# Moving routing weights into the store of the expert results, and combining with a 0/1 matrix in six open banks

## The edit

The 0/1 matrix `PT` is transposed to `Pj` in place of the weighted `CT`. `CT` becomes one sum over the token tiles; two matmuls with ones sum it over the partitions, and VectorE copies that to `slot_weight`, the weight of each sorted slot. `put` multiplies by it. Behind the experts ScalarE rounds each half-block to `yj_high`, VectorE subtracts for `yj_low`, and for each of five blocks of sorted pairs twelve rounded matmuls add the high and the low part to six banks (three tiles, two halves), which are all finished by the last block. The order on VectorE and ScalarE changes with that: the four pieces of the gate's weights stand between the half-blocks, and the loads of the flag `crowded` stand before the last four experts.

```diff
@@ -210,20 +210,22 @@
         PT = rounded("permutation", 61440, [P, TILES, PAIRS])

         x_parts = rounded("x_parts", 0, [P, 5, D])
-        CT = at(69120, [P, TILES, PAIRS])
+        CT = at(69120, [P, PAIRS])
         YsT = at(61440, [P, KD, SORTED])
         p_tm = at(84992, [P, TILES, PLE])
         xg = at(88064, [P, 2, KD * WIN])
         weighted = at(88064, [P, PAIRS])
         iota = at(92160, [P, PAIRS])
-        Pj = at(0, [P, 5, T])
+        Pj = rounded("Pj", 0, [P, 5, T])
+        slot_weight = at(92160, [P, SORTED])
         pe_s = at(10240, [P, TILES, D])
         pT = at(22528, [P, 2, T])
         sig, gg, hh = (at(25088 + 512 * i, [P, P]) for i in range(3))
         hT = at(8448, [P, P])
         y_s = at(6400, [P, 512])

-        Yj = at(38912, [P, 5, D])
+        yj_high = rounded("yj_high", 38912, [P, 5, D])
+        yj_low = rounded_in_ring("yj_low", 0, [P, 2, D])
         x2 = at(61440, [P, TILES, D])

         x2_high = rounded("x2_high", 73728, [P, KD, T + ROWS[2]])
@@ -351,8 +353,8 @@

         PAIR_BANKS = (4, 5, 6, 2, 3)

-        def yt_out(copy, g):
-            return copy(Yj[:, g // 2, 512 * (g % 2):512 * (g % 2 + 1)], bank[g % 6][:, :])
+        def half_of(g):
+            return slice(512 * (g % 2), 512 * (g % 2 + 1))

         block = ctx.enter_context(nc.Block())

@@ -756,23 +758,22 @@
                 four_experts(i * 4 + 5)
             for j in range(5):
                 embedding_out(j)
+            act.wait_ge(starts_set, 1)
+            crowded = act.value_load(flag[0:1, 0:1], min_val=0, max_val=1)
             four_experts(EARLY + 1)
             hidden_out(main, EXPERTS)
             result_out(main, EXPERTS)
-            act.wait_ge(starts_set, 1)
-            crowded = act.value_load(flag[0:1, 0:1], min_val=0, max_val=1)
             with act.If(crowded > 0):
                 with act.Fori(0, EXPERTS * WINDOWS) as n:
                     gate_sigmoid(over, n + 1, bank[0])
                     hidden_out(over, n + 1)
                     result_out(over, n + 1)

-            for g in range(1, 10, 2):
+            for g in range(10):
                 act.wait_ge(yt_ps, g + 1)
-                yt_out(nc.scalar.copy, g).then_inc(yt_a, 1)
-
-            for c in range(4):
-                high_piece(gw_high, c, U_GATE)
+                nc.scalar.copy(yj_high[:, g // 2, half_of(g)], bank[6 + g % 2][:, :]).then_inc(yt_a, 1)
+                if g % 2 == 1 and g < 8:
+                    high_piece(gw_high, g // 2, U_GATE)

             def high_columns(t):

@@ -1160,10 +1161,16 @@

             for t in range(TILES):
                 r = ROWS[t]
-                V.tensor_scalar(CT[0:r, t, :], iota[0:r, :], pos1[0:r, t:t + 1], c1[0:r, t:t + 1], ALU.is_equal, ALU.mult)
-                link(V.tensor_scalar(weighted[0:r, :], iota[0:r, :], pos2[0:r, t:t + 1], c2[0:r, t:t + 1], ALU.is_equal, ALU.mult))
-                V.tensor_tensor(CT[0:r, t, :], CT[0:r, t, :], weighted[0:r, :], ALU.add).then_inc(ct_set, 1)
-                dve.wait_ge(ct_set, t + 1)
+                for pos, c in ((pos1, c1), (pos2, c2)):
+                    if t == 0 and pos is pos1:
+                        link(V.tensor_scalar(CT[:, :], iota[:, :], pos[:, 0:1], c[:, 0:1], ALU.is_equal, ALU.mult))
+                        continue
+                    link(V.tensor_scalar(weighted[0:r, :], iota[0:r, :], pos[0:r, t:t + 1], c[0:r, t:t + 1], ALU.is_equal, ALU.mult))
+                    last = V.tensor_tensor(CT[0:r, :], CT[0:r, :], weighted[0:r, :], ALU.add)
+                    if t < 2 or pos is pos1:
+                        link(last)
+            last.then_inc(ct_set, 1)
+            dve.wait_ge(ct_set, 1)


             def pick(b, place, done):
@@ -1180,8 +1187,9 @@
             def put(q, n, b, place):

                 dve.wait_ge(q["yt"], n)
-                V.tensor_copy(YsT[:, :, bass.ds(place, WIN)].rearrange("p (d c) n -> p c d n", d=2),
-                              b[:, :].rearrange("p (c d n) -> p c d n", c=4, d=2)).then_inc(q["out"], 1)
+                V.tensor_tensor(YsT[:, :, bass.ds(place, WIN)].rearrange("p (d c) n -> p c d n", d=2),
+                                b[:, :].rearrange("p (c d n) -> p c d n", c=4, d=2),
+                                slot_weight[:, bass.ds(place, WIN)].unsqueeze(1).unsqueeze(1).to_broadcast([P, 4, 2, WIN]), ALU.mult).then_inc(q["out"], 1)
                 dve.wait_ge(q["out"], n)

             dve.wait_ge(pads_set, 1)
@@ -1193,6 +1201,12 @@
                 dve.wait_ge(ga_ps, 16 + n + 1)
                 V.tensor_copy(Pj[:, n, :], bank[PAIR_BANKS[n]][:, 0:T]).then_inc(pj_set, 1)
             pick(1, dve.value_load(start_i[0:1, 0, 1:2], min_val=0, max_val=PAIRS), main["xg"])
+            V.memset(slot_weight[:, PAIRS:SORTED], 0.0)
+            for hf in range(2):
+                dve.wait_ge(ct_set, 2 + hf)
+                last = V.tensor_copy(slot_weight[:, 320 * hf:320 * (hf + 1)], bank[6 + hf][:, 0:320])
+            link(last)
+
             def four_experts(first, place):


@@ -1209,11 +1223,9 @@
             four_experts(1, [None] + [place(e) for e in range(6)])
             with dve.Fori(0, EARLY // 4 - 1) as i:
                 four_experts(i * 4 + 5, [place(i * 4 + (3 + j)) for j in range(7)])
+            crowded = dve.value_load(flag[0:1, 0:1], min_val=0, max_val=1)
             four_experts(EARLY + 1, [place(e) for e in range(EARLY - 1, EXPERTS)])
             put(main, EXPERTS, bank[4 + 1], place(EXPERTS - 1))
-
-
-            crowded = dve.value_load(flag[0:1, 0:1], min_val=0, max_val=1)
             with dve.If(crowded > 0):
                 with dve.Fori(0, EXPERTS) as e:
                     for w in range(WINDOWS):
@@ -1224,16 +1236,11 @@
                         put(over, n, bank[4], place)
             V.memset(scratch[:, 2:3], 0.0).then_inc(moe_done, 1)

-            for g in range(0, 10, 2):
-                dve.wait_ge(yt_ps, g + 1)
-                yt_out(V.tensor_copy, g).then_inc(yt_v, 1)
-            dve.wait_ge(late_here, 80)
             def combined(j):

-                dve.wait_ge(cm_ps, j + 1)
-                for t, p, c in halves(j):
-                    last = V.scalar_tensor_tensor(x2[0:ROWS[t], t, c], x1[0:ROWS[t], t, c], ALPHA, bank[6 + j % 2][p, :], ALU.mult, ALU.add)
-                last.then_inc(cm_used, 1)
+                dve.wait_ge(cm_ps, 4 + j + 1)
+                t, c = j // 2, half_of(j)
+                V.scalar_tensor_tensor(x2[0:ROWS[t], t, c], x1[0:ROWS[t], t, c], ALPHA, bank[j][0:ROWS[t], :], ALU.mult, ALU.add).then_inc(cm_used, 1)

             def low_gate(c):
                 low_piece(gw_low, gw_high, c, U_GATE, Z_JOBS + 2 * KD + 4)
@@ -1247,21 +1254,26 @@
                     V.tensor_tensor(dst, four(bank[2 * t + g], ROWS[t]), x2_high[:, c, P * t:P * t + ROWS[t]].bitcast(F32), ALU.subtract).then_inc(x2t_v, 1)

             def norm2(t):
-                dve.wait_ge(cm_used, min(2 * t + 2, 5))
+                dve.wait_ge(cm_used, 2 * t + 2)
                 layer_norm(x2, t, ln2[:, 0:D], ln2[:, D:2 * D], TILES + t + 1, x2_set)

-            low_gate(0)
-            low_gate(1)
+            for g in range(10):
+                dve.wait_ge(yt_a, g + 1)
+                if g >= 4:
+                    dve.wait_ge(cm_ps, g // 2 - 1)
+                V.tensor_tensor(yj_low[:, g // 2 % 2, half_of(g)], bank[6 + g % 2][:, :], yj_high[:, g // 2, half_of(g)].bitcast(F32), ALU.subtract).then_inc(yt_v, 1)
+                if g % 2 == 1 and g < 8:
+                    low_gate(g // 2)
+            dve.wait_ge(late_here, 80)
             combined(0)
-            low_gate(2)
             combined(1)
             norm2(0)
             combined(2)
-            low_gate(3)
             combined(3)
             low_columns(0)
+            norm2(1)
             combined(4)
-            norm2(1)
+            combined(5)

             def gates(j):

@@ -1618,14 +1630,13 @@
                 gather(j, (4,), 2).then_inc(ga_ps, 1)

             pe.wait_ge(starts_set, 1)
-            pe.wait_ge(ct_set, TILES)
             pe.wait_ge(ga_out, 12)
             for n in range(5):
                 if n == 3:
                     pe.wait_ge(ga_out, 16)
                 for t in range(TILES):
                     r = ROWS[t]
-                    last = nc.tensor.transpose(bank[PAIR_BANKS[n]][:, P * t:P * t + r], CT[0:r, t, P * n:P * (n + 1)], ident[0:r, 0:r])
+                    last = nc.tensor.transpose(bank[PAIR_BANKS[n]][:, P * t:P * t + r], PT[0:r, t, P * n:P * (n + 1)].bitcast(F32), ident[0:r, 0:r])
                 last.then_inc(ga_ps, 1)


@@ -1672,6 +1683,11 @@
                             (lambda: turn_hidden(main, first + (j - 1))) if behind[j] > 0 else None)
                     if behind[j] > 1:
                         turn_result(main, first + (j - 2), bank[4 + j % 2])
+                    if behind[j] == 0:
+                        pe.wait_ge(ct_set, 1)
+                        pe.wait_ge(pj_set, 5)
```

(60 more changed lines are left out.)

## What the kernel has to compute

```python
# hier_moe: one group of 8 experts and the 2 best experts of it for each token
comb = g_w[:, None, None] * oh_g[:, :, None] * w_e[:, None, :]     # routing weights
for g in range(4):
    h = silu(einsum('nd,edf->nef', xt, w_gate[g])) * einsum('nd,edf->nef', xt, w_up[g])
    y = y + einsum('nef,efd->nd', h * comb[:, g, :, None], w_down[g])
...
x2 = layer_norm(ALPHA * x1 + moe, ln2_g, ln2_b)
gate = sigmoid(x2 @ w_ple_gate + b_ple_gate)
x3 = layer_norm(ALPHA * x2 + gate * (p_emb @ w_ple), ln3_g, ln3_b)
```

## The kernel as it stood

| | us |
|---|---|
| median of three runs (lowest to highest) | 623.49 (622.39 to 624.87) |
| the profiled execution's own time | 621.98 |
| its span in the trace | 620.3 |
| TensorE busy | 539.6 |
| VectorE busy | 296.7 |
| ScalarE busy | 216.8 |
| mean granted TensorE clock | 0.945 |

### Its profile

The page is one execution under the profiler, slowest core; times in us unless marked ns, Lnnn a source line. Parts: engine busy times, 40 slices in busy tenths (PEclk is TensorE's granted clock), DMA queues, the critical chain, the costliest instruction groups (busy, mean ns, idle before and its releaser), DMA issues.

```text
span 620.3 us, 9483 instructions
## 1 busy us (share of the span) xinstructions
PE 539.6 (87%) x3616; PEld 390.4 (63%) x3616; DVE 296.7 (48%) x605; ACT 216.8 (35%) x372; POOL 63.2 (10%) x89
## 2 busy tenths in 40 slices
PE   3999799999988979739997979798987999799990
PEld 2999688888978977639554535444444544364770
DVE  3443876563698675688321212212122212257866
ACT  4434778875652250323211111111111121161432
POOL 2100003320455200030000000000000000000121
PEclk9899989999999989857999989898999899989996
DMA  8995247754319400690399999999999999800001
GB/s 279 366 334 186 72 117 231 240 187 171 125 33 319 171 2 0 250 418 10 144 408 417 416 418 417 418 419 417 418 417 418 416 418 324 307 2 0 2 34 51
DMA packets 51643, 151.86 MB, mean 245 GB/s; under 512 B 3088, under 2 KB 27861, under 8 KB 43280
## 3 DMA queue, kind: packets, MB, share of 16 engines
q1 hardware_dynamic: 47058, 137.72, 58.1%
q0 software_dynamic: 3728, 12.08, 6.0%
q10 hardware_dynamic: 822, 1.59, 0.7%
HBM read 148.59 MB, written 2.90 MB: 244 GB/s over the span
## 4 chain that ended last, share of the span: by engine, by line
PE 74%; DVE 12%; DVEq 5%; issue 5%; ACT 2%; DMA 1%; POOL 0%; POOLq 0%; SPq 0%; ACTq 0%
PE bank L1639 17%; PE bank L1363 15%; PE bank L1342 8%; PE bank L1654 8%; DVEq L1207 5%; PE bank L1544 5%; PE bank L1748 4%; PE bank L1661 3%; PE bank L1604 2%; PE bank L1321 2%; PE bank L1702 1%; PE bank L1647 1%; DVE arena L971 1%; PE bank L1417 1%; PE bank L1736 1%
## 5 line engine op out<-in xcount | busy, mean ns | idle before, releaser
L1639 PE MATMUL bank<-ring,arena 128*64 128x256 f32 x1024 | 128.3, 395 | 0.0
L1639 PEld LDWEIGHTS bank<-ring,arena 128*64 128x64 f32 x1024 | 72.8, 141 | 51.0 <-issue 20.5
L1183 DVE COPY arena<-bank 128x512 f32 x32 | 22.2, 692 | 144.3 <-PE bank L1661 144.3
L1363 PE MATMUL bank<-x_high,w_high 128*128 128x320 f32 x256 | 82.5, 322 | 2.7 <-DVE w_low L838 2.7
L1363 PE MATMUL bank<-x_low,w_high 128*128 128x320 f32 x256 | 80.3, 313 | 0.0
L1363 PE MATMUL bank<-x_high,w_low 128*128 128x320 f32 x256 | 80.1, 313 | 0.0
L1654 PE MATMUL bank<-ring,arena 128*64 128x512 f32 x256 | 62.1, 606 | 0.0
L838 DVE TENSOR_TENSOR w_low<-ring,w_high 128x1024 fp32r<-128x1024 f32 x32 | 39.9, 1253 | 31.4 <-ACT w_high L557 31.4
L1363 PEld LDWEIGHTS bank<-x_high,w_high 128*128 128x128 f32 x256 | 49.2, 192 | 3.3 <-issue 3.1
L1363 PEld LDWEIGHTS bank<-x_low,w_high 128*128 128x128 f32 x256 | 49.3, 193 | 0.1
L1363 PEld LDWEIGHTS bank<-x_high,w_low 128*128 128x128 f32 x256 | 49.1, 192 | 0.0
(11 more groups left out here) (284 smaller groups left out, 919.8 us busy)
## 6 DMA issues: line engine op xcount, KB each, us to landing
ring<-in_w_gate_dram SPq DMA_DIRECT2D x32, 1024.0 KB, 12.2
ring<-in_w_up_dram SPq DMA_DIRECT2D x32, 1024.0 KB, 13.3
ring<-in_w_down_dram SPq DMA_DIRECT2D x32, 1024.0 KB, 10.6
ring<-in_w_in_dram SPq DMA_DIRECT2D x16, 1024.0 KB, 10.3
arena<-in_cache_k_dram POOLq DMA_DIRECT2D x16, 256.0 KB, 4.0
arena<-in_cache_v_dram POOLq DMA_DIRECT2D x16, 256.0 KB, 3.2
ring<-in_w_o_dram SPq DMA_DIRECT2D x4, 1024.0 KB, 6.0
ring<-in_w_ple_gate_dram SPq DMA_DIRECT2D x4, 1024.0 KB, 11.9
```

Of the source, the lines that this page charges most:

```text
L1183: V.tensor_copy(YsT[:, :, bass.ds(place, WIN)].rearrange("p (d c) n -> p c d n", d=2), b[:, :].rearrange("p (c d n) -> p c d n", c=4, d=2) ...
L1363: last = mm(bank[j % 2][:, 0:T], w[:, j % 4, k, :], x[:, k, :], start=(k == n == 0), stop=(k == KD - 1 and n == 2))
L1639: last = mm(b[WIN * f:WIN * (f + 1), 0:256].rearrange("p (s n) -> p s n", s=2), x[:, WIN * k:WIN * (k + 1)], w[:, :, k, P * f:P * (f + 1)] ...
```

## Measured

The edit cost 0.98% of the run time.

The changed kernel takes 629.9 us (626.4 to 633.32) against 624.18 us (621.62 to 627.35): 1.0098 times the time before, 95% interval 1.0071 to 1.0125. It is slower by about 5.7 us.

What follows compares the result with a forecast made beforehand. TensorE was taken to set the pace behind the last expert. Handover 2, flag load 0.6, clock 2, less combination 2 and shorter stop 1.8, gave about +0.8 us: 624.3 us, range 619 to 629, chances 0.26 faster, 0.47 same, 0.27 slower.

Steps and rivals of the forecast that it cites:

- the handover sized at 2 us: Start of the experts: VectorE waits for two TensorE sums and copies them, 0.49 us each, before its place loads; about 2 us later.
- the clock in the expert stage: Between expert 2 and the last expert: the prediction held no term for a changed TensorE clock there.
- The combination: Behind the last expert: first gate product about 29 us behind the first transposes, against 31 before, a gain of 2.
- The norm and split of tile 0 lie open: After the combination: residual adds, tile 0's norm, transposes and split, about 9 us, no longer run under the combination.
- The clock that falls in the gap before the gate: TensorE stands still for several us before the gate; a lower granted clock afterwards gives back about 2 us.
- some 8 us fewer of matmul time: Combination: 60 rounded matmuls take 13.9 us instead of 21.9, 8 us less, not expected to come out in full.
- The register load of the flag ahead of the last four experts: Before the last four experts: one more register load stands there, costing 0.6 us.
- The shorter stop behind the experts: Before the transposes behind the experts: the stop of 2.31 us shrinks by about 1 to 2 us; 1.8 in the sum.
- The store with the multiplication: In the experts' stores: the scaling store is as wide as the copy it replaces, so it adds nothing.

## Review

### Why the prediction was wrong

The prediction was 624.3 us, no change, from five terms. The measured outcome is 5.7 us slower, and the main cause is the handover of the slot weights at the start of the experts: two sums on TensorE that VectorE waits for and copies before it loads the experts' places. With the weights set to one instead, and so without the sums, the wait and the copies, the kernel took 624.22 us, 0.9999 times the kernel before (0.9967 to 1.003). The whole loss hangs on this step: 4.0 us of it directly, and the rest, as far as the traces show, by way of TensorE's clock in the stage that now starts later.

- **The step that failed: the handover sized at 2 us.** The stretch from the first transpose of the permutation to expert 2's sigmoid grew by 4.0 us (10.87 to 14.88), and fell back to 10.86 without the handover. The 2 us held two copies of 0.49 us and left about 1 us for the sums and the wait. Expert 1's gate and up products, 3.6 us that stand ahead of the sums in TensorE's queue, have no place in that. VectorE stood 2.44 us until these and the first sum were done, and copied for 1.03 us. Its loads of places, about 3.7 us that TensorE also waits for, came only behind that. Putting the sums ahead of those products saved 1.07 us of the 4.0: the sums then waited for other copies, ran at a granted 0.50 (2.47 us instead of 1.29), and held expert 1 back. Some 1.6 us of what was left is that lower clock, by an estimate from the two traces; so how much a better place in the queue is worth stays open, and no run shows a place that costs nothing.
- **The term that was put at nothing: the clock in the expert stage.** At every fourth expert TensorE stops, because VectorE loads the next places. Behind some of these stops it runs at a lower granted clock for a while, which costs about 1.6 us each time. From expert 2's sigmoid to the last expert's the four traces with four such falls and the flag's load in that stage took 226.44 to 226.56 us; the two with six falls, the changed kernel's among them, 229.63 and 229.70. The five traces with a handover all have a fall at the stop of expert 5 (0.72 in the changed kernel) and none at that of expert 9; the three without it, the kernel before among them, have it the other way round. With a handover there were four to six falls in the stage, without it four in each trace. So a later start seems to decide also which stops meet a falling clock, and here it met as many or more.

  That is a pattern of single executions: no run delays the start by other means than the handover, and none shows how many falls the usual execution has. The handover, with up to two more falls, makes 4.0 to 7.2 us, and the times show 5.7. Against the kernel before, the handover, the flag's load, the shorter stop and the combination (below) make 4.0 + 0.6 - 1.2 - 0.65 = 2.8 us, and two more falls of 1.6 us give the 6.0 us that the two traces differ by in these stages: in that pair, about half of the loss is the clock.

  The Trainium skill, "TensorE: Matmul & The Clock Gate", section "Loop structure matters more than you think", says that long DMA waits between matmuls let TensorE go cold. The traces agree in that the falls stand behind stops, with 0.72 and 0.68 against 1.00; the stops here are waits for VectorE and not for DMA. Why one stop has a fall and its neighbour none, no run here shows.
- **The combination: right, gain and loss.** 29 us from the first transposes to the first gate product were forecast, against 31 before; it was 27.9 against 30.7. The norm and split of tile 0 lie open, as forecast, and are in that length. The clock that falls in the gap before the gate was forecast to give back 2 us: the gate's first 24 products took 8.17 us at a granted 0.68, and 5.84 at 1.00 when 15 idle products (matmuls whose result nothing uses) filled the gap; the way to the gate's next piece was then 2.46 us shorter, and the kernel took 626.82 us (1.0054, 1.0027 to 1.008) instead of 629.9. What is left of some 8 us fewer of matmul time is 0.65 us (36.93 against 37.58 to the gate's next piece; 36.94 and 37.00 in two more traces of that code, and 38.44 in a fourth, where the clock fell earlier). The rest went into the norm that no longer runs under the combination, and into the clock.
- **The register load of the flag ahead of the last four experts: right, 0.6 us.** With the flag's loads put back behind the last expert the time from expert 29's sigmoid to expert 30's, across a stop, was 7.63 us instead of 8.24 to 8.97 (the upper end is a fallen clock again).
- **The shorter stop behind the experts: counted at 1.8 us, measured 1.2.** VectorE's load of the flag, 0.6 us of the chain of waits, is about half of that. The other half is TensorE's last wait, 2.31 us before and 1.09 to 1.95 us in all seven traces of the changed code, 1.44 with the loads put back; so the loads don't explain it, and what does remains open.
- **The store with the multiplication, forecast to be as wide as the copy: right.** It takes 692 ns, as the copy did.

### What to carry to other kernels

When work leaves the end of a kernel at the price of a handover between two engines at its beginning, price it at the beginning: read there which engine is late by how much, and count what stands ahead in each queue. A later start can also change where TensorE's clock falls in the stage behind it; here that was zero to two more falls of 1.6 us. A combination that finishes all its banks together can hand its saving back, if the work that waits for the first bank used to run under the rest; here 8 us became 0.65. When a gap is to be filled to hold the clock, measure it from TensorE's own last instruction and not from where the chain of waits leaves TensorE: 24 products overfilled it and gained 0.5 us, 15 gained 2.46.

### What the runs showed of the hardware

- In the trace with the sums ahead of expert 1's products, TensorE ran them at a granted 0.50 after an idle stretch of only 0.68 us, straight behind 15 transposes at 0.99. In the changed kernel expert 1's products, which follow the same transposes without that pause, were granted 1.00. This is one trace; what brought the fall, it doesn't show.
- At the stop of expert 5 TensorE stood idle for 3.21 us behind the same work in the changed kernel and in the one without the handover, and was granted 0.72 behind it in the first and 1.00 in the second. The length of the stop alone doesn't decide whether the clock falls.
- Where the clock falls in the expert stage repeats for the earlier stops and goes with how late the stage starts behind the first transposes: with a start 3 to 4 us later the fall stood at the stop of expert 5 instead of expert 9, in five traces against three. The form of the store shows no part in that: the kernel before, with a copy, and the two variants without the handover, with a multiplication, have their falls at the same four stops.
